# Halved first transfers on two queues, matmuls on ones ahead of the first product, and a reordered last layer norm, in a two-block transformer kernel

## The edit

Start: slab 0 is fetched and split in two halves of 512 columns, with a signal for each half, and the product reads a half when that half is split. The gains and tile 1 of x are fetched by the queue of ScalarE, the rest as before by that of SyncE. Before its first product TensorE runs 11 matmuls of a 128 x 128 tile of ones by itself into a bank that is overwritten later.

End: ScalarE copies the first halves of the gain and shift rows into two PSUM banks that are free by then, and VectorE reads them there for the first half of the columns. ScalarE normalizes the second half of a block in that block's turn, and no longer after the root of the next block. The last half block is finished and stored in two pieces of 256 columns, the second of them from ScalarE's queue.

```diff
+PIECE = 256
+WARM = 11
@@ tok_act
+            if o.norm == "last":
+                act.wait_ge(*o.rows_in(32))
+                for n, row in enumerate((grow, brow)):
+                    act.wait_ge(*o.added(n + 1))
+                    act.activation(ps[:, o.sums[n], :], row[:, 0:S], ACT.Copy).then_inc(o.lent.sem, 1)
...
-                if o.norm == "last" and b:
-                    last_norm_act(act, b - 1)
+                if o.norm == "last" and b < SB - 1:
+                    last_norm_act(act, b)
@@ tok_dve
-                    dve.wait_ge(*o.rows_in(32))
+                    dve.wait_ge(*o.lent(2))
                     dve.wait_ge(*o.mean(b + 1))
                     for half in range(2 if b == SB - 1 else 1):
                         h = tokens(b, half)
-                        dve.scalar_tensor_tensor(out=h, in0=h, scalar=mean, in1=grow[:, half * S:(half + 1) * S],
+                        gains = grow[:, S:] if half else ps[:, o.sums[0], :]
+                        dve.scalar_tensor_tensor(out=h, in0=h, scalar=mean, in1=gains,
                                                  op0=ALU.subtract, op1=ALU.mult).then_inc(o.centered.sem, 1)
...
-                    for half in range(2 if b == SB - 1 else 1):
-                        h = tokens(b, half)
-                        dve.wait_ge(*o.centered(b + 1 + half))
-                        dve.scalar_tensor_tensor(out=h, in0=h, scalar=r, in1=brow[:, half * S:(half + 1) * S],
+                    h = tokens(b, 0)
+                    dve.wait_ge(*o.centered(b + 1))
+                    dve.scalar_tensor_tensor(out=h, in0=h, scalar=r, in1=ps[:, o.sums[1], :],
+                                             op0=ALU.mult, op1=ALU.add).then_inc(o.final.sem, 1)
+                    for c in range(2 if b == SB - 1 else 0):
+                        h = tokens(b, 1)[:, c * PIECE:(c + 1) * PIECE]
+                        dve.wait_ge(*o.centered(b + 2))
+                        dve.scalar_tensor_tensor(out=h, in0=h, scalar=r,
+                                                 in1=brow[:, S + c * PIECE:S + (c + 1) * PIECE],
                                                  op0=ALU.mult, op1=ALU.add).then_inc(o.final.sem, 1)
@@ stick_v_pe
-                pe.wait_ge(lo_done, n + 1)
                 for t in range(2):
+                    if n == 0 and t == 0:
+                        pe.wait_ge(first_lo, 1)
+                    elif t == 0 or n == 0:
+                        pe.wait_ge(lo_done, n + 1)
@@ sync
-            fetch(sp, PH["stick"], 0, 0, wait=False)
-            sp.dma_start(vec[:, :], vectors).then_inc(vec_in, 16)
-            for j in range(KT):
+            sp.dma_start(raw[0][:, 0:S], weights[0][:, 0:S]).then_inc(first_raw, 16)
+            for j in (0, 2, 3, 4, 5, 6, 7):
                 sp.dma_start(hT[:, j, :], x_t[j * P:(j + 1) * P, :]).then_inc(x_in[j], 16)
+                if j == 0:
+                    sp.dma_start(raw[0][:, S:], weights[0][:, S:]).then_inc(raw_ready[0], 16)
...
+            sp.wait_ge(*o_up3.final(SB + 1))
+            sp.dma_start(out_t[(SB - 1) * P:S, S:S + PIECE], tokens(SB - 1, 1)[:, 0:PIECE]).then_inc(out_done, 16)
@@ tensor
+            pe.wait_ge(ones_made, 1)
+            for _ in range(WARM):
+                pe.matmul(ps[:, 5, 0:P], ones[:, :], ones[:, :], start=True, stop=True)
@@ scalar
+            act.dma_start(vec[:, :], vectors).then_inc(vec_in, 16)
+            act.dma_start(hT[:, 1, :], x_t[P:2 * P, :]).then_inc(x_in[1], 16)
             act.wait_ge(ones_made, 4)
             act.activation(tiny[:, 0:1], tiny[:, 0:1], ACT.Copy)
-            split_hi(act, PH["stick"], 0, 0, wait=False)
+            act.wait_ge(first_raw, 16)
+            act.activation(wh[0][:, 0:S], raw[0][:, 0:S], ACT.Copy).then_inc(first_hi, 1)
             act.wait_ge(vec_in, 16)
             for j in range(KT):
                 rms_act_x(act, r_in, [j])
+                if j == 0:
+                    act.wait_ge(raw_ready[0], 16)
+                    act.activation(wh[0][:, S:], raw[0][:, S:], ACT.Copy).then_inc(hi_done, 1)
...
+            act.wait_ge(*o_up3.final(SB + 2))
+            act.dma_start(out_t[(SB - 1) * P:S, S + PIECE:D], tokens(SB - 1, 1)[:, PIECE:S]).then_inc(out_done, 16)
@@ vector
-            split_lo(dve, PH["stick"], 0, 0)
+            dve.wait_ge(first_hi, 1)
+            dve.tensor_tensor(wl[0][:, 0:S], raw[0][:, 0:S], wh[0][:, 0:S].bitcast(F32),
+                              ALU.subtract).then_inc(first_lo, 1)
...
+                if j == 0:
+                    dve.wait_ge(hi_done, 1)
+                    dve.tensor_tensor(wl[0][:, S:], raw[0][:, S:], wh[0][:, S:].bitcast(F32),
+                                      ALU.subtract).then_inc(lo_done, 1)
```

More of the change, by code:

```diff
@@ L223, in program @@
         ones_made = sem("ones_made")
+        first_raw, first_hi, first_lo = sem("first_raw"), sem("first_hi"), sem("first_lo")
         out_done = sem("out_done")
@@ L586, in __init__ @@
                 ends = SB + 1 if norm == "last" else 0
-                self.centered, self.final = Signal("tok_centered", ends), Signal("tok_final", ends)
+                self.centered = Signal("tok_centered", ends)
+                self.final = Signal("tok_final", ends + 1 if ends else 0)
+                self.lent = Signal("tok_lent", 2 if ends else 0)
             def at(self, half, k):
@@ L2281, in _ @@
             for b in range(SB):
[L2282 to L2289, removed]
+                sp.wait_ge(*o_up3.final(b + 1))
+                sp.dma_start(out_t[b * P:(b + 1) * P, 0:S], tokens(b, 0)).then_inc(out_done, 16)
+                if b < SB - 1:
+                    sp.wait_ge(last_final, b + 1)
+                    sp.dma_start(out_t[b * P:(b + 1) * P, S:D], tokens(b, 1)).then_inc(out_done, 16)
+            sp.wait_ge(*o_up3.final(SB + 1))
+            sp.dma_start(out_t[(SB - 1) * P:S, S:S + PIECE], tokens(SB - 1, 1)[:, 0:PIECE]).then_inc(out_done, 16)
+            sp.wait_ge(out_done, 16 * (2 * SB + 1))
         @block.gpsimd
```

## The program it belongs to

```python
def first_block(x, norm_mix, w_qkv_a, ...):
    ...
        hn = _rmsnorm(h, norm_mix[layer])
            q, k, v = jnp.split(hn @ w_qkv_a[layer], 3, axis=-1)
...
def layer_norm(x, g, b):
    mu = xf.mean(-1, keepdims=True)
    var = jnp.square(xf - mu).mean(-1, keepdims=True)
    y = (xf - mu) * lax.rsqrt(var + LN_EPS) * g.astype(jnp.float32) + b.astype(jnp.float32)
...
def second_block(x, ...):
    ...
        ff = conv_ffn(h, ffn_w_in[layer], ffn_conv_w[layer], ffn_conv_b[layer], ffn_w_out[layer])
        h = layer_norm(ALPHA * h + ff, ln_ffn_g[layer], ln_ffn_b[layer])
```

## Where the time went without the edit

| | |
|---|---|
| median of three runs | 2469.2 us (2467.67 to 2469.4) |
| the profiled execution | 2472.39 us, span 2470.6 us |
| TensorE busy | 2419.3 us, 98% of the span |
| VectorE, ScalarE, GpSimd busy | 57%, 37%, 7% |
| DMA, mean over the span | 89 GB/s |
| granted TensorE clock, mean | 0.994 |

### Profiler output for the unedited kernel

One profiled execution on the slowest core, in us unless ns is written; L12 is line 12 of the kernel. 1 busy time (PEld: TensorE's weight loads), 2 busy tenths in 40 slices (PEclk: granted clock), 3 DMA queues, 4 the chain that ended last, 5 costly groups with the idle time before them and its releaser, 6 DMA issues.

```text
span 2470.6 us, 31182 instructions
## 1 busy us (share of the span) xinstructions
PE 2419.3 (98%) x11620; PEld 1976.2 (80%) x11620; DVE 1398.3 (57%) x2268; ACT 907.1 (37%) x1295; POOL 160.9 (7%) x171
## 2 busy tenths in 40 slices
PE   8999999999999999999999999999999999999998
PEld 7777888888777788888788888788888877888886
DVE  3676655533666555543366765766643665666644
ACT  4444322223756432222333333533321564433312
POOL 0000000000000000000020000000030461000031
PEclk9999999999999999999999999999999999999999
DMA  4112233223122223222311112222223312223232
GB/s 171 54 62 74 94 98 98 85 94 102 60 68 69 85 97 99 93 81 90 131 58 68 51 68 94 84 96 93 93 86 110 130 52 86 94 94 100 78 116 89
DMA packets 60791, 218.94 MB, mean 89 GB/s; under 512 B 6773, under 2 KB 7061, under 8 KB 60576
## 3 DMA queue, kind: packets, MB, share of 16 engines
q1 hardware_dynamic: 58608, 208.74, 25.5%
q0 software_dynamic: 2064, 8.97, 1.0%
q10 hardware_dynamic: 32, 0.02, 0.0%
HBM read 215.59 MB, written 2.12 MB: 88 GB/s over the span
## 4 chain that ended last, share of the span: by engine, by line
PE 87%; DVE 7%; ACT 4%; issue 1%; DMA 0%; DVEq 0%; ACTq 0%
PE ps L258 27%; PE ps L260 26%; PE ps L259 26%; PE ps L1955 2%; DVE stick_left L1341 1%; PE ps L1029 1%; DVE stick_p L1347 1%; ACT window_p L1622 1%; DVE wl L252 1%; PE ps L1146 1%; PE ps L1017 1%; PE ps L1166 1%; PE ps L1043 1%; ACT wh L244 1%; DVE window_p L1684 0%
## 5 line engine op out<-in xcount | busy, mean ns | idle before, releaser
L258 PE MATMUL ps<-xh,wh 128*128 128x512 f32 x1936 | 771.8, 399 | 8.6 <-DVE xl L875 4.2
L260 PE MATMUL ps<-xh,wl 128*128 128x512 f32 x1936 | 756.6, 391 | 0.0
L259 PE MATMUL ps<-xl,wh 128*128 128x512 f32 x1936 | 756.1, 391 | 0.0
L244 ACT ACTIVATE wh<-raw 128x1024 fp32r<-128x1024 f32 x332 | 348.8, 1055 | 509.7 <-PE ps L260 490.6
L252 DVE TENSOR_TENSOR wl<-raw,wh 128x1024 fp32r<-128x1024 f32 x332 | 409.8, 1236 | 208.6 <-ACT wh L244 206.9
L258 PEld LDWEIGHTS ps<-xh,wh 128*128 128x128 f32 x1936 | 365.0, 189 | 88.1 <-issue 6.4
L260 PEld LDWEIGHTS ps<-xh,wl 128*128 128x128 f32 x1936 | 364.8, 188 | 77.5
L259 PEld LDWEIGHTS ps<-xl,wh 128*128 128x128 f32 x1936 | 365.5, 189 | 74.4 <-issue 2.2
L258 PE MATMUL ps<-wh,up_ah 128*128 128x512 f32 x528 | 205.7, 390 | 1.1 <-DVE wl L413 1.1
L260 PE MATMUL ps<-wh,up_al 128*128 128x512 f32 x528 | 205.4, 389 | 0.0
L259 PE MATMUL ps<-wl,up_ah 128*128 128x512 f32 x528 | 205.4, 389 | 0.0
(11 more groups left out here) (266 smaller groups left out, 3144.1 us busy)
## 6 DMA issues: line engine op xcount, KB each, us to landing
raw<-weights SPq DMA_DIRECT2D x388, 512.0 KB, 3.5
cst<-rows_d POOLq DMA_DIRECT2D x9, 512.0 KB, 4.8
hT<-x_t SPq DMA_DIRECT2D x8, 256.0 KB, 6.6
hgrn_mask<-levels POOLq DMA_DIRECT2D x1, 2048.0 KB, 7.6
window_bias<-bias_rows POOLq DMA_DIRECT2D x1, 2048.0 KB, 9.8
out_t<-hT SPq DMA_DIRECT2D x8, 256.0 KB, 2.2
cst<-consts SPq DMA_DIRECT2D x1, 832.0 KB, 8.6
cvt<-conv SPq DMA_DIRECT2D x1, 176.0 KB, 8.5
```

Of the source, the lines that this page charges most:

```text
L244: act.activation(wh[slot][:, :], raw[slot][:, :], ACT.Copy).then_inc(hi_done, 1)
L258: pe.matmul(out, w_hi, m_hi, start=first, stop=False, **kw)
L259: pe.matmul(out, w_hi, m_lo, start=False, stop=False, **kw)
L260: return pe.matmul(out, w_lo, m_hi, start=False, stop=last, **kw)
```

## On the chip

The kernel needs nearly the same time, 0.23% less.

| | before | changed |
|---|---|---|
| median of 22 runs, us | 2470.34 | 2464.11 |
| lowest to highest, us | 2465.65 to 2473.5 | 2460.61 to 2470.38 |
| ratio to before, 95% interval | | 0.9977 (0.9971 to 0.9983) |
| profiled span, us | 2470.6 | 2462.3 |
| first product, start, us | 7.74 | 7.13 |

The change made the kernel faster by 0.23%, that is 0.0023 x 2470.3 = 5.7 us (the medians lie 6.2 us apart). The runs of one kernel spread over 8 to 10 us, so single runs say little here; the stretches at the two ends of the traces say more.

A forecast was written before the change was run, and what follows sets the result against it. TensorE, busy for 98% of the span, was taken as the bound, leaving gains only at the ends: start 3.5 + end 2.1 = 5.6 us. Some tenths lost in waits; predicted 2463.8 us (0.22% faster), range 2461.6 to 2466.4 us.

The forecast's parts named there:

- The change can only win at the two ends: Whole kernel: TensorE is busy 98% of the span, so gains come only at the first data and the last norm.
- The first product 1.2 us earlier: Start: tile 0 of x lands and is split earlier, first product at about 6.5 us; cautious bound 7.4 us.
- a shorter split: Start: with half of slab 0 ahead, tile 0 can be split earlier; no separate size given.
- 2.4 us by the clock: Start: ones from about 1 us bring full clock by about 6 us, saving 12 x 0.20 us on the first matmuls.
- the danger, that the ones end too early and the clock falls again: Start: with tile 0 no earlier either, only the end's gain is left, 2467 us; no separate chance given.
- 2.1 us at the end: End: PSUM row, GpSimd's earlier last block and smaller last store save this, after up to 0.5 us for overlap.
- forecast 0.45: End: the block before the last, whose work delayed the last addition, gets about 0.45 us shorter.
- forecast 1.75: Tail: two multiply-adds slowed beside GpSimd lose their delay, 3.23 - 1.48 = 1.75 us.
- the store: End: the smaller last store gives 0.1 or 0.2 us.
- The overlap with the second half's multiply: End: GpSimd may overlap the second half's multiply, costing up to 0.5 us.
- about 3 had been forecast: End: GpSimd's last block is moved about 3 us earlier.
- the start was taken too high, 3.5 us: Start in all: 1.2 us from the earlier first product and 2.4 us from the clock, taken as 3.5 us.

## Afterwards

### Why the prediction was right, and where it was off

The terms of the forecast summed to 5.6 us less, given as 2463.8 us or 0.22% faster; measured are 0.23% (0.17 to 0.29%) and a median of 2464.11 us. The main cause of the gain lies at the end of the program, where VectorE is no longer held up by GpSimd and the last stores leave sooner, 2.9 us in all: with the old end put back under the new start, the stretch from the last matmul's start to the end of the span went from 8.10 to 11.03 us, and the ratio to before from 0.9977 to 0.9992. The rest lies at the start, most of it the clock, which the matmuls on ones bring up to 2.4 GHz before the first product: without them nine of the product's steps took 0.43 us instead of 0.23, and the ratio was 0.9985. The intervals of the three ratios (0.9971 to 0.9983, 0.9982 to 1.0001, 0.9976 to 0.9995) overlap, so the sizes below are those of the traces.

1. *The change can only win at the two ends.* Right. The profiled pair differs by 8.3 us, of which 3.0 lie ahead of the third slab's products and 2.9 behind the last matmul. The other 2.4 us lie in the middle and are not the change's: a kernel with exactly the old code there had a middle 4.5 us shorter than the profile of before. Stretches of half clock come and go there from one execution to the next (granted clock 0.91 against 0.96 between 1220 and 1260 us), and what they cost, estimated from the granted clock in windows of 40 us, is of the size of these differences.

2. *The first product 1.2 us earlier, by the halved slab and the second queue.* This term was mis-sized. It was 0.61 us in the profile after (7.74 to 7.13 us), and in five profiles with this start the product began at 7.13, 7.12, 7.29, 8.11 and 7.61 us, 7.45 on average, against 7.74 and 7.61 us in the two with the old start: about 0.2 us. The forecast expected tile 0 of x to land earlier. It was issued 0.47 us earlier, but landed at 5.3 to 6.3 us in those five profiles and at 5.8 and 5.3 us in the two with the old start: no earlier landing is shown. The forecast named a shorter split as well but gave it no price, and took the tile for what released the product. There was a second wait, for VectorE, which in the old start was busy with the low part of the whole slab and came to the tile 0.25 and 0.64 us after its high part was finished; with half a slab it was idle and came 0.15 us after. This part of the gain, 0.1 and 0.5 us against the two old profiles, comes from the halved split. With tile 1 moved behind slab 0 on one queue, tile 0 took 3.83 us to land instead of 4.1 to 5.1, in a single execution. The Trainium skill, "DMA: Bandwidth & Descriptors", section "Issuing engines are not separate DMA queues", says that transfers from all issuing engines run on the same 16 DMA engines and interleave; the 3.83 us agree with that but do not prove it.

3. *2.4 us by the clock.* Right for the profiled execution: twelve steps of 0.43 us became 0.23 us, and without the ones slow steps were back (nine, worth 1.84 us). The prediction named the danger, that the ones end too early and the clock falls again, but not how near it is. TensorE stands still between the ones and the product. Over 1.08, 1.23, 1.52 and 1.56 us the clock stayed at 2.4 GHz; over 2.11 us it fell to 1.2 GHz soon after the product had begun, and over 2.46 us the product began at 1.2 GHz. The 2.11 us came from a late tile 0. The 2.46 us came with the ones added to the old kernel alone, and there it was the ones that were short: they ended at 5.15 us instead of 6.05, while the product began at 7.61 us, as it did with the new transfers in a profile that kept the clock. So it is not shown that the ones need the new transfers; the ratio with the ones alone, 0.9996 (0.9987 to 1.0006), does not tell a kept clock (0.9990) from a lost one either. The start is worth 3.0 us in a good execution and 0.4 us in the one with the late tile. Over the four profiles with the full start, the small matmul behind the second slab began at 19.0 us on average, 2.2 us earlier than before.

4. *2.1 us at the end.* The mechanism was right, the size too small; it is 2.9 us. The last block's residual addition now begins 0.42 us behind the last matmul's start instead of 0.87 (forecast 0.45, found 0.45). From that addition to VectorE's last instruction 4.83 us pass instead of 6.51 (forecast 1.75, found 1.68). The mis-sized term is the store: 0.1 or 0.2 us were forecast and 0.75 found, from 3.6 us behind VectorE's last instruction to 2.85. GpSimd's earlier end lets block 2's second half leave before the last block. With ScalarE's turn made late again and the store still split, that stretch was 3.99 us, even longer than the old 3.6: SyncE kept the last block's first half back for 2 us behind block 2's half, and the last two of its stores took 2.8 and 2.6 us to land instead of 2.1. No kernel had the split store by itself, so a gain by the smaller transfer alone is not shown. The overlap with the second half's multiply, for which up to 0.5 us had been set aside, did not occur: GpSimd was done 0.13 us before it. Its share of block 2 ended 2.72 us behind the last matmul's start instead of 6.83, 4.1 us earlier where about 3 had been forecast.

5. *Why VectorE was held up.* In these traces VectorE's instructions with both inputs in SBUF waited for GpSimd's running instruction, and those with one input in PSUM did not: beside GpSimd a multiply-add took 0.75 us with its row in PSUM, and two of half that size took 2.04 instead of 0.88 us with it in SBUF. The Trainium skill, "SBUF — State Buffer", section "SBUF: two separate sides", says that VectorE with two SBUF inputs and a GpSimd instruction that reads SBUF share a pair of ports which one of them holds for its whole instruction; the 0.75 and the 2.04 us agree with that. The early turn and the PSUM rows are both needed: with the rows back in SBUF the end took 9.24 us, with the late turn 10.40 us, with both 8.10 us, each time with the split last store; with none of the three it took 11.03 us. So the turn with the store saves 1.8 us, the PSUM rows with the store 0.6, and all together 2.9.

That the total came out so close is luck in part: the start was taken too high, 3.5 us against 3.0 in the profile after and 2.2 on average, and the end too low, 2.1 us against 2.9. What stays open is how much of tile 0's landing time is the second queue's, as it spread by 1 us between executions of the same start, and how much of the store's gain is the split's.

### What to carry to other kernels

Matmuls on ones paid here where they reached close to the first product: look at the idle time between the two, leave a margin for ones that run short and for data that land late. Before speeding up a transfer, look whether the engine that has to work on the data is free when they land. A last phase on several engines is limited by where they meet: let VectorE read one input from PSUM while GpSimd works in SBUF, and finish the side engine's share early enough for its store to be gone before the last one, as a queue that issues in program order holds finished data back behind it. Where the runs of one kernel differ by more than the change does, compare the stretches that the change touches, and take several profiles of a start that waits for DMA.

### What the runs showed of the hardware that was not expected

- The granted clock fell about 1.2 us after TensorE was at work again (work from 8.11 us, half clock from about 9.3 us to 12.3 us, after 2.11 us without work), and it stayed down for about 3 us of full work.
- The same 11 matmuls on ones (22 passes in the trace) took 4.16, 4.66, 4.78, 5.01, 5.06 and 5.07 us in six profiles. Between 4.0 and 5.0 us of the span ten passes ran in the shortest and seven in each of the others, so the clock rose at different moments of the same code.
- GpSimd is held up as well: its 512-column multiply took 1.53 us instead of 1.27 where, with ScalarE's turn made late, it began beside a VectorE instruction with both inputs in SBUF.
